# Four modulation chunks summed on VectorE, throwaway products in TensorE's waits, and the last down matrix in two halves

**Trace summary.** How to read it: one execution, slowest core, us unless ns; L and a number is a source line. 1 busy time by engine, 2 the same in 40 slices (tenths; PEclk the granted TensorE clock), 3 DMA queues, 4 the chain that set the end, 5 groups by cost and what they waited for, 6 DMA issues and landing times.

```text
span 1571.5 us, 25432 instructions
## 1 busy us (share of the span) xinstructions
PE 1296.0 (82%) x11158; PEld 837.0 (53%) x11158; DVE 514.4 (33%) x975; ACT 194.8 (12%) x400; POOL 41.3 (3%) x84
## 2 busy tenths in 40 slices
PE   4999887666666666666666799999999999999998
PEld 3786454433344334343333666558644467688843
DVE  1236332111111111111111312542446464456653
ACT  4214100000000000000000122220011210111100
POOL 1111000000000000000000100000000000000000
PEclk9999999888888888888788899999999999999999
DMA  9957889999999999999999733333344335345541
GB/s 369 368 219 264 324 372 428 430 430 430 430 430 430 430 431 431 433 432 431 432 430 423 281 107 108 108 138 131 107 161 161 107 125 196 118 151 175 176 183 54
DMA packets 82490, 447.32 MB, mean 285 GB/s; under 512 B 3916, under 2 KB 27632, under 8 KB 67968
## 3 DMA queue, kind: packets, MB, share of 16 engines
q1 hardware_dynamic: 80160, 441.20, 70.0%
q10 hardware_dynamic: 1008, 3.74, 0.6%
q0 software_dynamic: 1264, 1.55, 0.4%
HBM read 445.41 MB, written 1.06 MB: 284 GB/s over the span
## 4 chain that ended last, share of the span: by engine, by line
issue 85%; PE 9%; DMA 2%; DVE 1%; POOL 1%; DVEq 0%; POOLq 0%; SPq 0%; ACT 0%
PE PS L1883 3%; PE PS L1869 2%; DMA mem<-in_w_mod 2%; PE PS L1954 2%; PE PS L1816 1%; PE PS L1808 0%; PE PS L2015 0%; PE PS L2056 0%; DVEq L1090 0%; DVE mem L1099 0%; DVE mem L1130 0%; POOL mem L625 0%; DVE mem L1089 0%; POOL mem L572 0%; PE PS L1943 0%
## 5 line engine op out<-in xcount | busy, mean ns | idle before, releaser
L2056 PE MATMUL PS<-mem 128*32 128x192 f32 x4096 | 209.6, 365 | 108.5 <-DMA mem<-in_w_up 75.7
L2056 PEld LDWEIGHTS PS<-mem 128*32 128x32 f32 x4096 | 150.5, 122 | 161.1 <-DMA mem<-in_w_up 86.2
L2064 PE MATMUL PS<-mem 128*32 128x256 f32 x1536 | 140.7, 540 | 101.1 <-DMA mem<-in_w_down 95.2
L2064 PEld LDWEIGHTS PS<-mem 128*32 128x32 f32 x1536 | 62.9, 151 | 172.5 <-DMA mem<-in_w_down 106.4
L2117 PE MATMUL PS<-mem 128*128 128x256 f32 (+1 forms) x392 | 124.1, 472 | 1.1 <-issue 1.1
L2483 PE MATMUL PS<-mem 128*128 128x256 f32 x560 | 122.6, 379 | 0.0
L2099 PE MATMUL PS<-mem 128*128 128x256 f32 (+1 forms) x512 | 115.6, 387 | 0.8 <-DVE mem L1347 0.8
L2483 PEld LDWEIGHTS PS<-mem 128*128 128x128 f32 x560 | 105.6, 190 | 14.2 <-ACT mem L968 0.3
L1273 DVE TENSOR_TENSOR mem<-mem,PS 128x192 f32<-128x192 f32 x32 | 11.3, 354 | 302.8 <-ACT mem L773 302.8
L2099 PEld LDWEIGHTS PS<-mem 128*128 128x128 f32 x512 | 96.8, 190 | 18.1 <-DVE mem L1347 1.2
L2326 PE MATMUL PS<-mem 128*128 128x512 f32 x224 | 98.4, 594 | 0.7 <-ACT mem L889 0.7
(11 more groups left out here) (343 smaller groups left out, 1335.9 us busy)
## 6 DMA issues: line engine op xcount, KB each, us to landing
mem<-in_w_gate SPq DMA_DIRECT2D x32, 3072.0 KB, 38.7
mem<-in_w_up SPq DMA_DIRECT2D x32, 3072.0 KB, 39.2
mem<-in_w_down SPq DMA_DIRECT2D x32, 3072.0 KB, 38.7
mem<-in_w_in SPq DMA_DIRECT2D x26, 2048.0 KB, 7.8
mem<-in_w_mod SPq DMA_DIRECT2D x12, 2048.0 KB, 16.7
mem<-in_w_ffn_in SPq DMA_DIRECT2D x22, 1024.0 KB, 6.6
mem<-in_w_ffn_out SPq DMA_DIRECT2D x5, 2048.0 KB, 7.9
mem<-in_w_ret_out SPq DMA_DIRECT2D x4, 2048.0 KB, 7.9
```

What stands on the lines that cost most here:

```text
L2056: last = mm(PS[32 * gg:32 * gg + 32, 2 * h + 1, 192 * j:192 * j + 192], xTe[:, h, c, :], w[:, o:o + 192], start=c == 0 and j == 0, stop=c ...
L2064: last = mm(PS[32 * gg:32 * gg + 32, 2 * h, 0:256], hTe[:, h, j, :], slots[:, 3 * h + 2, o:o + 256], start=j == 0, stop=j == JE - 1, skip_ ...
```

**Timings so far.**

| what | value |
|---|---|
| time, median of 3 runs | 1574.33 us (1571.95 to 1577.77) |
| profiled execution | 1573.36 us, span 1571.5 us |
| TensorE busy | 1296.0 us (82%) |
| VectorE busy | 514.4 us (33%) |
| ScalarE busy | 194.8 us (12%) |
| mean granted TensorE clock | 0.927 of full speed |
| bytes moved by DMA | 447.32 MB, mean 285 GB/s |

**Computes.**

```python
def modulation(cond, w_mod, b_mod):                 # w_mod: 1024 x 6144
    mod = jax.nn.silu(cond) @ w_mod + b_mod
    return jnp.split(mod[..., None, :], N_MOD, axis=-1)

    # trunk_layer
    sh1, sc1, gt1, sh2, sc2, gt2 = modulation(c, w_mod, b_mod)
    csh1, csc1, cgt1, csh2, csc2, cgt2 = modulation(c_ctx, w_mod, b_mod)
    ...
    x_new = x + gt1 * merge_out(ax, convx, attn_out_g, conv_out_g, w_out)
    hx2 = rms_norm(x_new, norm2_g) * (1.0 + sc2) + sh2
    x_new = x_new + gt2 * hier_moe(hx2, w_group, w_router, w_gate, w_up, w_down)

    # hier_moe, for each of 32 experts (1024 -> 768 -> 1024) and the tokens that chose it
    return (jax.nn.silu(xb @ w_gate[e]) * (xb @ w_up[e])) @ w_down[e]

    # second block
    mix = hybrid_mixer(rmsnorm(h, norm_mix_pre[l]), w_in[l], w_ret_out[l], w_sb_out[l], w_out[l])
    h = h + rmsnorm(mix, norm_mix_post[l])
    ff = swiglu(rmsnorm(h, norm_ffn_pre[l]), w_ffn_in[l], w_ffn_out[l])
```

**Patch.** Chunks 0 to 3 of W_B are no longer multiplied on TensorE one by one. VectorE scales chunk 0 by its column of the condition, and adds chunks 1, 2 and 3, each scaled, into the chunk's own slot; TensorE then multiplies the sum once, by ones. The slots of these chunks come free with the new semaphore `modB_acc`. In routing, the residual products move ahead of the choice of experts, and throwaway products of the identity (`keep_busy`) are put into waits of TensorE. The last pair of experts leaves the loop; its last down matrix is loaded in two halves, and its product waits for each. At the boundary of the blocks the copies of the turned rows are reordered, so that the first projection can begin with half of them.

```diff
+            def accumulated(k):
+                chunk_landed(v, W_B, k)
+                if k == 0:
+                    v.tensor_scalar(chunk(W_B, 0), chunk(W_B, 0), condT[:, 0, 0:1], None, ALU.mult)
+                else:
+                    v.drain()
+                    v.scalar_tensor_tensor(chunk(W_B, k), chunk(W_B, k), condT[:, k, 0:1], chunk(W_B, k - 1), ALU.mult, ALU.add)\
+                        .then_inc(S["modB_acc"], 2 if k == 1 else 1)
             for t in range(4):
+                if t == 2:
+                    for k in range(ACC):          # ACC = 3
+                        accumulated(k)
...
                 last.then_inc(S["qk_ready"], 1)
+            accumulated(ACC)
             v.wait_ge(S["qkT_psum"], 3)
...
             def modulate_B(k):
-                chunk_landed(pe, W_B, k)
-                modulate(k, chunk(W_B, k), 8, 4).then_inc(S["mod_psum"], 1)
+                if k == ACC:
+                    pe.wait_ge(S["modB_acc"], ACC + 1)
+                    by = K["ones"][:, 0:32]
+                else:
+                    chunk_landed(pe, W_B, k)
+                    by = condT[:, k, :]
+                modulate(k, chunk(W_B, k), 8, 4, by, k == ACC).then_inc(S["mod_psum"], 1)
...
-            modulate_B(0)
-            modulate_B(1)
             chunk_landed(pe, W_Q)
...
-            modulate_B(2)
             conv_blocks(W_GB, 0)
...
+            def keep_busy(bank, n):
+                for _ in range(n):
+                    mm(PS[:, bank, 0:P], ident, ident, start=True, stop=True, skip_group_check=True)
...
             last.then_inc(S["logit_psum"], 1)
+            for gg in range(3):
+                residual(gg)
+            pe.wait_ge(S["gexp_in"], 1)
+            residual(3)
+            pe.wait_ge(S["eexp_in"], 1)
+            keep_busy(1, 2)
             pe.wait_ge(S["onehot_ready"], 1)
...
-            for gg in range(3):
-                residual(gg)
+            keep_busy(1, 6)
...
                 if first:
-                    residual(3)
+                    keep_busy(3, 3)
...
+                if last_one:
+                    keep_busy(0, 4)
                 pe.wait_ge(S["he_ready"], n * 2 + (h + 1))
                 pe.wait_ge(w_full[3 * h + 2], n * 16 + (16 * used[3 * h + 2] + 16))
                 for j in range(JE):
+                    if last_one and j == JE // 2:
+                        keep_busy(0, 4)
+                        pe.wait_ge(S["w_half"], 16)
...
+            keep_busy(0, 16)
             for n in range(4):
                 t, h = n // 2, n % 2
                 pe.wait_ge(S["hn_ready"], 1 + t)
...
-            for n in range(4):                    # VectorE, copies of the turned rows
+            for n in (0, 2, 1, 3):
                 t, h = n // 2, n % 2
                 last = normed_T(...)
-            last.then_inc(S["hnT_ready"], 1)
+                if t == 1:
+                    last.then_inc(S["hnT_ready"], 1)
...
                 for c in range(KD):               # TensorE, first projection of the second block
+                    if halves and c == KD // 2:
+                        pe.wait_ge(S["hnT_ready"], 2)
```

More of the change, by code:

```diff
@@ L267, in build @@
                   "ld_vec2 vec2_psum vec2_ready qkv_psum qkv_evac gbgc_psum gbgc_evac u_psum u_evac "
-                  "modB_rows modB_out ld_gate2 ld_rowmods qksq_done qksq_sum qk_rstd qk_ready qkT_psum qkT_ready "
+                  "modB_acc modB_rows modB_out ld_gate2 ld_rowmods qksq_done qksq_sum qk_rstd qk_ready qkT_psum qkT_ready "
                   "conv_ready convsq_done convms_psum convsd_done conv_done s_psum negmax_ready p_ready scaled_ready pT_psum "
@@ L271, in build @@
                   "xT_psum xT_ready lgT_psum lgT_ready logit_psum gexp_in gexp_out eexp_in eexp_out onehot_ready rank_psum route_ready "
-                  "pick_ready x1sq_done w_first xe_psum xe_ready gu_psum silu_ready he_ready ye_psum "
+                  "pick_ready x1sq_done w_first w_half xe_psum xe_ready gu_psum silu_ready he_ready ye_psum "
                   "back_psum back_ready y_ready comb_psum ld_final q_ready fsq_done f_rstd ld_consts2 ld_posts "
@@ L289, in build @@
         W_A, W_B, W_KV, W_Q, W_GB, W_GC, W_U = range(7)
+        ACC = 3
         order = [(W_A, 0, 0), (W_A, 1, 1), (W_A, 2, 2), (W_A, 3, 3), (W_KV, 0, 4), (W_Q, 0, 5), (W_B, 0, 0), (W_B, 1, 1),
@@ L293, in build @@
         freed = {W_Q: ("qkv_psum", 6), W_GB: ("gbgc_psum", 4), W_GC: ("gbgc_psum", 8), W_U: ("u_psum", 4)}
-        freed_mod = {W_A: 1, W_B: 5}
+        freed_mod = {W_A: 1, W_B: 5 - ACC}
         landed, used, slot_of, before_it = {}, [0] * 6, {}, {}
@@ L472, in _ @@
                     name, value = ("mod_psum", freed_mod[prior[0]] + prior[1]) if prior[0] in freed_mod else freed[prior[0]]
+                    if prior[0] == W_B and prior[1] < ACC:
+                        name, value = "modB_acc", prior[1] + 2
                     sp.wait_ge(S[name], value)
@@ L484, in _ @@
             sp.dma_start(wo_conv, w_out[:, CV:2 * CV, :]).then_inc(w_full[4], 16)
-            sp.wait_ge(S["mod_psum"], 12)
+            sp.wait_ge(S["mod_psum"], 12 - ACC)
             heads = A["w_out"][0:512, :].rearrange("(g j d) n -> g d j n", g=2, j=4)
@@ L493, in load, with load_halves, load_pair @@
                 sp.dma_start(dst, w[:, bass.ds(e, 1)]).then_inc(w_full[s], 16)
-            def load_pair(it, before, first=False):
+            def load_halves(s, e):
+                dst = slots[:, s, :].rearrange("p (o j d) -> p o j d", o=1, d=D)
+                half = JE // 2
+                sp.dma_start(dst[:, :, 0:half], w_down[:, e:e + 1, 0:half]).then_inc(w_full[s], 16)
+                sp.dma_start(dst[:, :, half:JE], w_down[:, e:e + 1, half:JE]).then_inc(S["w_half"], 16)
+            def load_pair(it, before, first=False, last=False):
                 for h in range(2):
@@ L504, in load_pair @@
                             sp.wait_ge(S["ye_psum"], before * 2 + (h + 1))
-                        load(s, it * 2 + h)
-            sp.wait_ge(S["mod_psum"], 12)
+                        if last and s == 5:
+                            load_halves(s, it * 2 + h)
+                        else:
+                            load(s, it * 2 + h)
+            sp.wait_ge(S["mod_psum"], 12 - ACC)
             for s in range(3):
@@ L520, in _ @@
             load_pair(1, 0, first=True)
-            with sp.Fori(1, PAIRS - 1) as it:
+            with sp.Fori(1, PAIRS - 2) as it:
                 load_pair(it + 1, it)
+            load_pair(PAIRS - 1, PAIRS - 2, last=True)
             sp.wait_ge(S["route_ready"], 1)
@@ L1121, in _ @@
             v.wait_ge(S["ld_rows"], 112)
-            v.wait_ge(S["mod_psum"], 12)
+            v.wait_ge(S["mod_psum"], 12 - ACC)
             for half in range(2):
@@ L1809, in transposes, with modulate @@
                 return last
-            def modulate(c, w, groups, bank):
+            def modulate(c, w, groups, bank, by, first):
                 for n in range(groups):
@@ L1815, in modulate @@
                         o = CW * n + P * gg
-                        last = mm(PS[32 * gg:32 * gg + 32, bank + n // 4, P * (n % 4):P * (n % 4) + P], condT[:, c, :], w[:, o:o + P],
-                                  start=c == 0 and n % 4 == 0, stop=c == KD - 1, skip_group_check=True)
+                        last = mm(PS[32 * gg:32 * gg + 32, bank + n // 4, P * (n % 4):P * (n % 4) + P], by, w[:, o:o + P],
+                                  start=first and n % 4 == 0, stop=c == KD - 1, skip_group_check=True)
                 return last
@@ L1823, in modulate_A @@
                 for half in range(2):
-                    last = modulate(2 * k + half, chunk(W_A, k)[:, half], 4, 1)
+                    c = 2 * k + half
+                    last = modulate(c, chunk(W_A, k)[:, half], 4, 1, condT[:, c, :], c == 0)
                 last.then_inc(S["mod_psum"], 1)
             def modulate_B(k):
-                chunk_landed(pe, W_B, k)
-                modulate(k, chunk(W_B, k), 8, 4).then_inc(S["mod_psum"], 1)
+                if k == ACC:
+                    pe.wait_ge(S["modB_acc"], ACC + 1)
+                    by = K["ones"][:, 0:32]
+                else:
+                    chunk_landed(pe, W_B, k)
+                    by = condT[:, k, :]
+                modulate(k, chunk(W_B, k), 8, 4, by, k == ACC).then_inc(S["mod_psum"], 1)
             def xn_T(i):
@@ L2026, in _, with expert @@
             mm(PS[:, 3, 0:2 * E], K["ones"], pe_chosen, start=True, stop=True).then_inc(S["rank_psum"], 1)
-            for gg in range(3):
-                residual(gg)
-            def expert(n, h, p, first=False):
+            keep_busy(1, 6)
+            def expert(n, h, p, first=False, last_one=False):
                 pe.wait_ge(S["pick_ready"], p)
@@ L2076, in _ @@
                 expert(0, h, 2 * h + 1, first=h == 0)
-            with pe.Fori(1, PAIRS) as it:
+            with pe.Fori(1, PAIRS - 1) as it:
                 for h in range(2):
```

(10 more changed lines are left out.)

**Forecast.** TensorE was taken to set the pace from 40 to 80 us, the DMA of expert weights after that. Gains of 5.5 + 1.3 + 2.5 + 1.2 = 10.5 us gave 1564 us, range 1558 to 1571.

**After the run.** New time over old: 0.9951, so close to no change.

| | before | after |
|---|---|---|
| median | 1574.33 us | 1565.46 us (1565.30 to 1566.93, 5 runs) |
| profiled execution, span | 1571.5 us | 1563.5 us |
| mean granted TensorE clock | 0.927 | 0.929 |

The ratio of after to before is 0.9951, 95% interval 0.9938 to 0.9964: 8.9 us less by the medians, 7.7 us by the ratio.

A forecast was written before the change was run, and what follows sets the result against it.

The forecast's parts named there:

- Chunk sum, forecast 5.5 us: Modulation stage: four chunk products become one, 5.9 us leave TensorE, VectorE's passes mostly fit its idle time; 5.5 us gained.
- The opposite case of the prediction: Modulation stage: third chunk lands late, VectorE passes delay query normalisation and slot refill about 12 us, giving 1577 us; slower 0.04.
- Passing through the expert stream: Expert weights: DMA-bound stream does not shorten, but its first transfers wait for TensorE's milestones, so an earlier start reaches its end.
- Routing, forecast 1.3 us: Routing: residual products end about 1.3 us after VectorE wrote the first choice; moved into the wait for it, 1.3 us gained.
- Last down product, forecast 2.5 us: Last expert: product half done before last bytes land, throwaway products holding the clock; 1.4 to 2.6 us remain, 2.5 us gained.
- Boundary, forecast 1.2 us of gain: Between blocks: starting the first projection on half of the turned rows saves some 1.2 us more of four 0.69 us copies.

**Why the prediction was nearly right in the sum and wrong at the boundary.**

**Main cause.** The kernel is 8.9 us faster (1574.33 to 1565.46 us) above all because the sum of four modulation chunks on VectorE took three products from TensorE at a place where it had no idle time. With that one part undone, and all else left changed, the kernel took 1571.85 us: 6.4 us of gain gone by the medians, 5.0 us of it seen in the traces of that stage. Routing brought 3.2 us (1568.68 us with it undone), the last expert 4.2 us by the medians and 3.2 us in the traces (1569.61 us with the matrix whole and no throwaway products). The throwaway products ahead of the turning of the rows cost 4.3 us: without them the kernel took 1561.17 us.

**Chunk sum, forecast 5.5 us: right.** From the start of the first projection to the conv blocks GB, TensorE took 30.17 us instead of 35.12 us, 5.0 us less. It is not the whole 5.7 us of the three products (3.70 and 1.96 us): 0.63 us came back as a wait for ScalarE in the place of two of them. VectorE's passes over 4096 columns took 4.48 us, against an upper bound of 4.9 us. The opposite case of the prediction, a third chunk that lands late and holds up the query normalisation, did begin: VectorE waited 4.62 us for that chunk and started the normalisation 2.5 us late. It cost nothing, because the rotations were still ready 0.5 us before TensorE asked for them. The 12 us that the prediction put on that case had no row behind them, and 1574.3 - 10.5 + 12 makes 1576 us, not 1577.

**Passing through the expert stream: right.** The stream of expert weights stayed at DMA share 1.00 and 430 to 431 GB/s in both traces. The lead of 9.2 us at the first expert was still 8.8 us at the last expert's second up half.

**Routing, forecast 1.3 us: mis-sized, it was 3.2 us.** The prediction moved the residual products (they add the residual rows into PSUM) out of the way of the first gather. It took their end (203.4 us) against the time when VectorE had written "the first choice", and its 1.3 us fits only the weighted choice, which ends at 202.05 us. The gather waits only for the plain choice, which the same timeline has ready at 200.58 us, 2.8 us ahead. Some 0.4 us more came from the ranking itself, which ran at half clock after 4.79 us of idle time, 0.69 and 0.64 us for its two products where the changed kernel shows 0.43 and 0.39 us. The run that undid routing undid both, so this division rests on the traces alone.

**Last down product, forecast 2.5 us: the mechanism was right.** The product was to be half done before the last bytes of its matrix land, with throwaway products holding the clock. It ended 1.50 us after the last bytes instead of 4.48 us, 3.0 us less in the traces. Of the 4.2 us that the medians give to the whole of it, the split holds 1.9 us (1567.39 us with the matrix whole but the clock kept up), the clock 2.2 us; the intervals of these runs overlap, and their traces have 1.3 and 1.9 us.

**Boundary, forecast 1.2 us of gain: this step failed.** The prediction counted the start of the first projection on half of the turned rows, and had no term for the 16 throwaway products ahead of the turning. From the end of the last down product to the first projection the lead shrank from 11.4 to 8.0 us, a loss of 3.4 us. The changed kernel's trace shows these products starting 6.07 us after the last expert, at the lower clock, and running 6.32 us, until 5.7 us after the row that the turning waits for. The turning at the upper clock gives 1.8 us back (1.91 us against 3.68), the reordered copies some 0.8 us (from the start of the turning to the projection 3.61 us in the run without the products, 4.46 us before); no run took the reordering out alone. What was overlooked is what lies between: a register load and a branch on the number of extra sweeps, in which TensorE did nothing for 5.0 to 6.2 us in every run that had the products. In the kernel before that stretch was hidden, since the normalised row came 6.6 us after the last expert. Moving the products ahead of the register load and the branch did not mend it (1564.67 us): 5.0 us of idle time then began after them.

So it was luck that the forecast of 1564 us came so near: a gain taken too small in routing and one too small in the last expert stood against a cost that was not seen. The prediction gave 0.72 to a gain of more than 0.5% and 0.24 to a time within 0.5%; the measured 0.49% (0.36 to 0.62) lies on the border of the two.

**TensorE's clock.** The traces have it at either of two levels, 1.2 and 2.4 GHz, granted 0.50 or 1.00. Directly behind the last expert 32 throwaway matmuls took 3.84 us; after 6.07 us of idle time the same 32 took 6.32 us, and left the clock up for the turning: granted 0.50 from 866 to 870 us, 1.00 from 874 us. The Trainium skill ("TensorE: Matmul & The Clock Gate", Part 1) calls the throttled state the default, which activity releases; the trace agrees, with 0.50 behind the idle time and 1.00 behind the products. So at this boundary the products raised the clock only by running at the lower one first, and that time was not idle time.

**What stays open.** What fills the 5 to 6 us at the branch was not taken apart by a run. The traces point at the fetching of instructions for its last part. In each of the six kernels that show the stretch, one 16 KB packet of the DMA queue q8, of the kind "instruction", moves inside it for about 1.1 us, and TensorE's next product starts 1.43 to 1.60 us after that packet ends. In the changed kernel it moves from 863.08 to 864.20 us and the products start at 865.64 us; with the products ahead of the branch it moves from 867.09 to 868.20 us and the turning starts at 869.67 us. That the packet holds TensorE's instructions behind the skipped loop is not shown, and neither is what takes the 2.4 to 3.5 us before it. The Trainium skill ("Advanced Engine Details and Errata", Control Flow Timing) has a compare-and-branch at about 108 ns; no row here shows the branch by itself. Nor is it settled why the last up product ran at the upper clock in some profiles (2.81 us) and at the lower in others (4.49 us before, 5.34 us with the chunk sum undone); it moves a single profile by some 2 us, and no effect of the edits on it can be told from chance.

**What to carry to other kernels.**

Work may be moved from a full engine to one that waits, even at 15.8 us on VectorE for the 5.0 us that the traces show on TensorE here, as long as the receiver is done before the first engine asks; measure that margin, here 0.5 us. Throwaway products pay only inside a wait that would be idle anyway: ahead of the last bytes of a matrix they brought some 2 us, at a hand-over behind a branch they cost 4.3 us. When reading how late a wait was, look up which of several writes releases it.

**What the runs showed of the hardware that was not expected.**

- TensorE's stretch of a register load and a branch was barely hidden by products moved ahead of it: 6.07 us idle in the changed kernel, still 5.00 us behind 3.84 us of such products. Near its end a packet of instructions moves, in the changed kernel until 1.44 us before the next product.
- Scaling 4096 columns by one value per partition took VectorE 2.35 us, the same pass with a second tensor added 4.48 us. The Trainium skill ("VectorE: DVE Perf Modes", Mode 2×_2P) says that float32 with a single tensor source runs at twice the rate of one with two; the trace agrees, at 1.9 times.
